# Pacing the weight stream of an eight-core decoder layer: a unit's transfer waits for the landing two units in front of it

## What was changed

Before unit n (n from 10 on) is issued, SyncE waits, beside the wait for a free buffer, until unit n - 2 has landed. So from the eleventh unit on at most two units are underway at once. What counts as landed is the same sum of 16s that ScalarE already waited for; it becomes a function. The order, the size and the number of the transfers stay as they were, and so does the work of every engine.

```diff
+UNDERWAY = 2
+PACED = range(RAW, U_END)
...
+def landings(n):
+
+    return 16 * (n // RAW + 1 - sum(f % RAW == n % RAW for f in FINE if f < n))
...
                 if n >= RAW:
                     sp.wait_ge(s.unit_done, n - RAW + 1)
+                if n in PACED:
+                    landed = n - UNDERWAY
+                    sp.wait_ge(s.raw_in[landed % RAW], landings(landed))
                 if n in FINE:
                     for k in range(UK):
                         sp.dma_start(raw[:, n % RAW, k_part(k)], unit_src(n)[:, k_part(k)]).then_inc(s.part_in[n][k], 16)
...
                     elif k == 0:
-                        act.wait_ge(s.raw_in[n % RAW], 16 * (n // RAW + 1 - sum(f % RAW == n % RAW for f in FINE if f < n)))
+                        act.wait_ge(s.raw_in[n % RAW], landings(n))
```

## The program it belongs to

```python
D_MODEL = 2048;  D_FF = 5632;  IN_COLS = 4608

z  = rms_norm(h) @ w_in                                  # 2048 x 4608
h  = h + concat(rms_norm(conv part), rms_norm(attention part)) @ w_out     # 2048 x 2048
hn = rms_norm(h)
h  = h + (silu(hn @ w_gate) * (hn @ w_up)) @ w_down      # 2 of 2048 x 5632, one of 5632 x 2048
y  = rms_norm(h)
```

## Baseline

| what | value |
| --- | --- |
| median time (3 executions, 602.21 to 603.4) | 602.57 us |
| the profiled execution's own time | 602.57 us |
| its span on the slowest core (core 3) | 600.8 us |
| spans of the eight cores | 597.5 to 600.8 us |
| mean granted TensorE clock, by core | 0.982 to 0.989 |
| PE busy | 562.7 us (94%) |
| VectorE busy | 479.7 us (80%) |
| ScalarE busy | 420.3 us (70%) |
| moved by DMA on the core | 196.84 MB, 328 GB/s over the span |
| time of the SyncE queue's packets | 95.5% of 16 engines' span |

### Profiler output for the unedited kernel

One profiled execution on the slowest core, in us unless ns is written; L12 is line 12 of the kernel. 1 busy time (PEld: TensorE's weight loads), 2 busy tenths in 40 slices (PEclk: granted clock), 3 DMA queues, 4 the chain that ended last, 5 costly groups with the idle time before them and its releaser, 6 DMA issues.

```text
span 600.8 us, 8177 instructions; the slowest of 8 cores (597.5 to 600.8 us)
## 1 busy us (share of the span) xinstructions
PE 562.7 (94%) x2572; PEld 339.6 (57%) x2572; DVE 479.7 (80%) x431; ACT 420.3 (70%) x457; POOL 24.9 (4%) x30
## 2 busy tenths in 40 slices
PE   5999999899989999989998898998989999999995
PEld 3676555566655565655555555555545655555552
DVE  3669879979989888787878777787778788788894
ACT  4966578878768777666666576766657577677684
POOL 1011000605000000000000000000000000000000
PEclk9999999899999999998999998999989999999998
DMA  7999999999999999999999999999999999999971
GB/s 227 328 350 335 325 340 344 341 343 341 333 335 340 341 343 346 337 341 341 335 348 341 337 343 344 332 347 338 340 335 344 341 343 343 333 341 343 338 266 45
DMA packets 30293, 196.84 MB, mean 328 GB/s; under 512 B 3684, under 2 KB 4366, under 8 KB 7212
## 3 DMA queue, kind: packets, MB, share of 16 engines
q1 hardware_dynamic: 29582, 195.25, 95.5%
q0 software_dynamic: 304, 0.69, 0.3%
q10 hardware_dynamic: 366, 0.37, 0.3%
HBM read 195.08 MB, written 1.21 MB: 327 GB/s over the span
## 4 chain that ended last, share of the span: by engine, by line
PE 64%; DMA 24%; issue 4%; DVE 3%; ACT 3%; SPq 1%; DVEq 0%; ACTq 0%
PE bank L436 20%; PE bank L427 20%; PE bank L428 20%; DMA raw<-w_ff_in 14%; DMA raw<-w_down_in 4%; DMA raw<-w_in_in 4%; ACT w_hi L722 2%; DMA x_t<-x_t_in 2%; DVE w_lo L1010 1%; PE bank L473 1%; SPq L403 1%; PE bank L502 1%; DVE f_tok L1164 1%; PE bank L468 0%; DVE score L1116 0%
## 5 line engine op out<-in xcount | busy, mean ns | idle before, releaser
L1010 DVE TENSOR_TENSOR w_lo<-raw,w_hi 128x2048 fp32r<-128x2048 f32 (+2 forms) x279 | 427.0, 1565 | 100.2 <-ACT w_hi L722 98.5
L722 ACT ACTIVATE w_hi<-raw 128x2048 fp32r<-128x2048 f32 (+2 forms) x280 | 361.4, 1323 | 152.6 <-DMA raw<-w_ff_in 58.3
L428 PE MATMUL bank<-w_hi,hn_lo 128*67 128x512 f32 x352 | 140.1, 398 | 0.0
L427 PE MATMUL bank<-w_hi,hn_hi 128*67 128x512 f32 x352 | 140.1, 398 | 0.0
L436 PE MATMUL bank<-w_lo,hn_hi 128*67 128x512 f32 x352 | 98.1, 401 | 0.0
L427 PE MATMUL bank<-w_hi,f_hi 128*67 128x512 f32 x176 | 69.8, 397 | 0.2 <-ACT w_hi L722 0.2
L428 PE MATMUL bank<-w_hi,f_lo 128*67 128x512 f32 x176 | 69.1, 392 | 0.0
L436 PEld LDWEIGHTS bank<-w_lo,hn_hi 128*67 128x67 f32 x352 | 49.3, 140 | 34.2 <-issue 2.4
L427 PE MATMUL bank<-w_hi,x_hi 128*67 128x512 f32 (+1 forms) x160 | 65.2, 407 | 3.7 <-ACT w_hi L722 3.7
L428 PEld LDWEIGHTS bank<-w_hi,hn_lo 128*67 128x67 f32 x352 | 49.0, 139 | 32.7 <-issue 1.0
L427 PEld LDWEIGHTS bank<-w_hi,hn_hi 128*67 128x67 f32 x352 | 48.9, 139 | 32.7 <-issue 1.0
(11 more groups left out here) (168 smaller groups left out, 277.6 us busy)
## 6 DMA issues: line engine op xcount, KB each, us to landing
raw<-w_ff_in SPq DMA_DIRECT2D x88, 1024.0 KB, 19.4
raw<-w_down_in SPq DMA_DIRECT2D x42, 1024.0 KB, 20.8
raw<-w_in_in SPq DMA_DIRECT2D x34, 1024.0 KB, 21.3
raw<-w_out_in SPq DMA_DIRECT2D x16, 1024.0 KB, 15.6
raw<-w_in_in SPq DMA_DIRECT2D x8, 256.0 KB, 8.7
raw<-w_down_in SPq DMA_DIRECT2D x8, 256.0 KB, 21.8
x_t<-x_t_in SPq DMA_DIRECT2D x4, 390.0 KB, 9.8
u_out<-u POOLq DMA_DIRECT2D x1, 276.0 KB, 8.0
```

What stands on the lines that cost most here:

```text
L427: mm(out, a_hi[:, k0 + k, cols], w, start=first and k == 0, stop=False)
L428: mm(out, a_lo[:, k0 + k, cols], w, start=False, stop=False)
L722: act.activation(w_hi[:, n % SPLIT, cols], raw[:, n % RAW, cols], ACT.Copy).then_inc(s.hi_made, 1)
L1010: dve.tensor_tensor(w_lo[:, n % RAW, cols], raw[:, n % RAW, cols], w_hi[:, n % SPLIT, cols].bitcast(F32), ALU.subtract).then_inc(s.lo_made, 1)
```

## Measured

New time over old: 1.091, so slower.

The kernel takes 658.3 us against 603.2 us on the same chips: ratio 1.091, 95% interval 1.089 to 1.094. The profiled execution took 660.72 us, its slowest core's span is 658.9 us. One of its six executions, 669.0 us with one die over 1% longer than the other at a lower clock, is left out of the ratio.

The account below looks back on a forecast made before the run. The prediction took the weight stream to bound the kernel and charged 0.01 us for each of 178 paced units, 1.8 us: 602.6 + 1.8, about 604.5 us, range 594 to 617 us.

Parts of the forecast that it names:

- What bounds the kernel: Whole kernel: the weight stream is the limit, DMA engines busy throughout at 340 to 342 GB/s, so lost time is on the path.
- The fixed cost: Between a unit's landing and the next data: an estimated 2.5 us, taken from the last store, against 3.08 us in hand.
- the foretold half microsecond: At each paced issue: 0.5 us to spare per unit, so on average nothing runs dry.
- The charge for late engines: In the paced stream: a late engine among 16 idles others now and then, 0.01 us for each of 178 units, 1.8 us.
- The price on the other side: In the paced stream: fixed cost above 3.08 us would cost some 0.1 us a unit, about 18 us.
- The way to a gain: In the weight stream: engines on the same unit get 1% more than 341 GB/s, ending near 597 us; chance of faster 0.33.

## Looking back

### Why the prediction was wrong

**The cause.** Two units underway are too few. A DMA engine then has one unit in hand when the next is issued, and from the last packet of a unit to the first packet of the unit that its landing releases some 2.6 us pass. The 16 engines do not finish a unit together, but the issue waits for the last of them. An engine that is ahead by more than its margin runs dry or nearly so. After the change, engines were idle 5.9% of the time instead of 1.3%, and the first packet of a transfer took about 617 ns instead of 392; these two, 0.16 and 0.225 us, less 0.04 us on the other packets, make up the 0.335 us by which a unit's 3.13 us grew to 3.46. Times 178 paced units it is some 60 us; the profiled executions differ by 58. With three units underway, nothing else changed, first packets were at 393 ns again and the kernel took 1.003 times the one before; with four, 1.001 with an interval that holds 1. So the depth of the queue is shown to be the cause, and where the time goes is measured; how much of it is due to the spread of the engines and how much to the time of refilling is argued below, not shown.

**What bounds the kernel: right.** The forecast said that the weight stream is the limit (DMA share 1.00, 340 to 342 GB/s) and that any time lost in it is paid in full. It was: after the change the chain that ended last is 93% transfers, and 0.335 us a unit on 178 units accounts for the whole difference. TensorE's clock was lower on one die in the profiled execution (0.873 against 0.965), yet the other executions, with both dies near 0.96, took as long.

The Trainium skill, "HBM Reference", section "Specifications (TRN2)", has about 358 GB/s for a core whose partner streams too and about 425 alone. The trace is near both: 341 GB/s before the change, and by an estimate from the commonest packet, 8 KB in 309 ns, 16 engines would bring 424 GB/s. No run here has a core alone, so it is not shown that sharing makes the mean 383 ns.

**The fixed cost: right in size, in part by luck.** The forecast put it at 2.5 us, from the last store of the result (4.0 us from issue to landing, less 1.5 us for its data). After the change 0.33 us pass from an engine's last packet to its semaphore increment, 0.07 us from the landing to the issue and 2.2 us to the first packet of an engine that had run dry: 2.6 us. Being under the 3.08 us of a unit, it left the foretold half microsecond. That a store's cost holds for a load was assumed, and the parts are not constant: with one unit underway the first packet came 1.1 us after the issue, the first packet itself took 761 ns, and a unit took 5.05 us, again 2.6 us more than eight packets at 309 ns.

**The charge for late engines: wrong, by a factor of 30.** This is the step that failed. The forecast granted that "a late engine among the 16 leaves others idle now and then" and put 0.01 us a unit on it, with no row on how far apart the engines land. Idle time and slow first packets together cost 0.335 us a unit. The half microsecond is the margin of the engine that lands last. The others are ahead of it, and the margin of each is smaller by its lead. An engine landed 0.88 us before the last on average, so by an estimate the average engine was some 0.4 us short; it lost 0.39 us in idle time and on its first packet. Before the change the first and the last of the 16 landings of a unit were 8.7 us apart on this core (6.0 us on the one with the least), two to three units: the engines drift apart, for packets differ (309 ns at the median, 588 and more for every tenth), and the deep queue let them. After it they were held to 1.45 us, three times the margin, and more than half of the first packets took over 450 ns (about a fifth before). An average rate and an average latency can't show this; the DMA share of 1.00 in the profile of before needed the deep queue.

**The price on the other side: too small a step.** The forecast saw the danger only if the fixed cost rose above 3.08 us, and priced that at 18 us. The fixed cost stayed below, and the loss was 55 us. The danger, as far as the measurements tell, was the wait for the last of 16 engines, which needs no fixed cost above a unit's time. So it is no merit of the forecast that the largest of its chances, 0.40, lay on slower: the sum that it gave for that side came from another mechanism.

**The way to a gain did not show.** The forecast's rival was that engines on the same unit get better service from the memory, 1% more than 341 GB/s. The rate fell to 302 to 313 GB/s. The seven later packets of a transfer did get 2% shorter (380 to 374 ns), but in the face of idle engines that is no sign of better service at full load. With each unit sent as two halves of 1024 columns, where engines hardly ran dry (idle 2.7% unpaced, 3.2% paced), pacing made packets about 6% longer and the kernel 4.5% slower.

**What stays open.** That spread, not latency alone, is behind the loss rests on three measurements: a loop of 5.05 us with one unit would allow 2.53 us a unit with two; the 2.6 us of refilling are less than a unit's 3.08; and only about half of the first packets are slow, not all. The times with three and four underway do not tell the two apart, for latency alone gives them too. Nor is it known why an engine that had run dry waited 2.2 us from the issue with two underway and 1.1 us with one: had it been 1.1 us with two as well, the margin would have been about as large as the spread. How the loss falls off with depth was not foretold by drawing packet times at random for 16 independent engines: that gave 3.44 us for two units (3.46 measured) but 6.3 us for one (5.05), and 10 us of loss for three where about 2 us were measured. Why packets were longer throughout when halves of 1024 columns were paced was not tried further. Issuing on the landing of only part of the engines would test the spread directly; it was not tried.

### What to carry to other kernels

A transfer that is spread over 16 engines is a barrier as soon as somebody waits for its landing before issuing more. For a stream that sets the time, the work in hand at the moment of issue should cover the time of refilling (2.6 us here) plus the lead of the fastest engine (1.45 us after the change, 2.6 us with three underway), so take two units of 3.1 us in hand, not one, and read the spread of the landings, not only the rate. Pacing to three units cost 0.3% here and to four nothing that could be measured, so a stream can be shortened that far if something else wants the queue short, but it gained nothing either.

### What the runs showed of the hardware

- The first packet of an engine with nothing queued behind is slow by itself: 761 ns against 320 ns for the next seven with one unit underway. After the change only about four in ten came after a gap (on core 3, from how often a packet starts right where a transfer's closing increment ends), and those that followed without one still took about 670 ns in the mean. An engine seems to work ahead into the next transfer when there is one; that is inferred.
- From the issue to an engine's first packet 1.1 us pass at the median with nothing else underway, and 2.2 us for an engine that ran dry with two units underway.
- Transfers of 64 partitions by 8 KB took 573 ns a packet and the stream fell to 230 GB/s, with the engines always busy. The Trainium skill, "SBUF — State Buffer", section "Door 1: The DMA port swizzle", has bit 6 of the partition number pick between the two ports of a cluster. By that rule 64 partitions reach 8 of 16 ports, and the trace agrees: nearly twice the 309 ns a packet. Halves along the columns, paced in the same way, made the kernel 8.1% slower instead of 40%.
- Packets of 4 KB took 199 ns in the mean, about half of the 383 ns of 8 KB, but the idle share rose from 1.3% to 2.7%, and the unpaced halves were 3.6% slower than whole units.
